# Conformer convolution module: depthwise convolution tile by tile, with each tile's layer norm and output projection put between

## Chip, cores and metric

One Trainium2 chip, 8 cores, each running the same program on its own data (one prompt of 2048 rows and 16 of the 128 sample rows). The time of a run is the device time of the slowest core in microseconds (us).

## The reference

A two-layer trunk. Layer 0 is a state-space and gated-MLP mixer, layer 1 a Conformer convolution module; each is followed by a residual layer norm, a ConvFFN and another residual layer norm. The part that the change touches, layer 1's mixer, cut to what matters:

```python
def _odd_mixer(x, cache, w_in, conv_w, conv_b, ln_g, ln_b, w_out):
    z = x @ w_in
    g = z[..., :D_C] * jax.nn.sigmoid(z[..., D_C:])          # D_C = 1024
    h, new_cache = _causal_dwconv(g, cache, conv_w, conv_b)  # 31 taps per channel
    h = jax.nn.silu(_layer_norm(h, ln_g, ln_b))
    return h @ w_out, new_cache
...
        xp = _layer_norm(ALPHA * xp + mp, ln_mix_g[l], ln_mix_b[l])
        xs = _layer_norm(ALPHA * xs + ms, ln_mix_g[l], ln_mix_b[l])
```

Prompts start from zeros in the convolution; each sample row is one new token whose 30 preceding rows come from a cache. The new caches are outputs too.

## The kernel before

**Layout and passes.** Activations lie with channels on the 128 partitions and positions along the free dimension; 1024 channels are 8 groups. The 2048 positions of a prompt are worked in two passes of 1024, `st` 0 and 1, and in each pass all four parts follow one another (`mixer_even`, `ffn`, `mixer_odd`, `ffn`). `tiles_of(st)` gives the tiles of a pass: two of 512 positions (ti 0 and 1), and in `st` 1 a third of the 16 sample rows (ti 2). `X32` is the residual stream in float32, `XB` its bfloat16 copy, which the next part reads.

**What sets the order.** There is no scheduler. `KB.op` and `KB.dma` append to one program, which is then cut into one instruction stream per engine, in the order in which the Python code emitted it; an engine waits at an instruction until the semaphores of its producers are there. PSUM has eight banks of 128x512, given out in turn by `bank()`. POOL carries the weight loads (they cast float32 to bfloat16), into three weight slots used in turn (`load_w2`, `load_wm`); SP carries the other transfers. In the convolution module neither of the two has anything else to do.

**mixer_odd.** First the gated input projection: for four pairs of channel groups, two products per group and tile on PE, Sigmoid on ACT, the multiply on DVE into `GB` (bfloat16, with 30 columns of the past in front). Then the depthwise convolution: per channel group `ct` DVE builds 31 diagonal 128x128 matrices (`dg`, one tensor_tensor of 128x3968, two buffers in turn), and per tile PE sums 31 matmuls, one per tap, over shifted views of `GB`; ACT evicts the bank with the bias into `H32` (float32). The 16 sample rows take another way: DVE multiplies the cache `CC` with the taps (`CT`), reduces it (`RED`), adds the new row's term, and ACT adds the bias. `CT` and `RED` have one buffer each. In `st` 1 the new caches are then transposed on PE, copied by ACT and stored.

After the convolution `HB` (bfloat16) is allocated over the temporary buffers, all tiles go through `ln_feat` with Silu, and `out_proj` loads the two halves of `w_out_c` and goes through the tiles: 8 banks of 8 matmuls each, a scalar_tensor_tensor on DVE that adds the bank to ALPHA times `X32`, and the residual layer norm of that tile.

**ln_feat** (one tile, 8 channel groups) works in four steps. ACT casts and squares each group (two buffers each), and PE sums both over the partitions with a matrix of 1/1024 into the banks `bm` and `be`. ACT squares the mean, DVE subtracts and clips, ACT takes Sqrt, DVE the reciprocal. DVE subtracts `bm` and multiplies by the reciprocal, per group. ACT applies gain, bias and function; the residual norm writes `X32` and then casts to `XB`:

```python
    for k in range(nk):
        CP("act", rb[:, :n], src(k), [src_b(k)], [rbb])
        MM(bm[:, :n], ones, rb[:, :n], k == 0, k == nk - 1, [rbb, b_ones_c], [bmb])
        ACT(sq[:, :n], src(k), AF.Square, [src_b(k)], [sqb])
        MM(be[:, :n], ones, sq[:, :n], k == 0, k == nk - 1, [sqb, b_ones_c], [beb])
...
    for k in range(nk):
        TT("dve", t1[:, :n], src(k), bm[:, :n], ALU.subtract, [src_b(k), bmb], [t1b])
        TT("dve", t2[:, :n], t1[:, :n], rs[:, :n], ALU.mult, [t1b, rsb], [t2b])
        ACT(dstb(k), t2[:, :n], func, [t2b, b_pcol], [dstb_b(k)], bias=bcol(k), scale=gcol(k))
```

**Lines of the trace.** Operations are recorded at the helpers: L420 is every bfloat16 matmul (`MM`), L423 every transpose, L426 every tensor_tensor (`TT`), L429 every scalar_tensor_tensor (`STT`), L435 tensor_scalar, L443 `ACT`, L447 `CP`, L627 the reciprocal, L116 every DMA. So rows are told apart by shape and place.

Of the kernel before, what the change touches and what calls it, by code (L numbers as in the profile page):

```python
# [10 lines left out]
ALU = mybir.AluOpType  # L11
AF = mybir.ActivationFunctionType
AX = mybir.AxisListType

ENGS = ("pe", "act", "dve", "pool", "sp")
ALPHA = (2.0 * 2) ** 0.25
# [3 lines left out]
NS = 16  # L20
# [269 lines left out]
PC = {}  # L290
# [105 lines left out]
def build_program(stages=("me", "f0", "mo", "f1")):  # L396
    nc = bass.Bass("TRN2", target_bir_lowering=False)
    kb = KB(nc)
    D = {}
# [14 lines left out]
    def bank():  # L414
        i = bank_rr[0]
        bank_rr[0] = (i + 1) % 8
        return banks[i][:, :], bank_buf[i]

    def MM(out, lhsT, rhs, start, stop, reads, writes):
        kb.op("pe", lambda e: e.matmul(out, lhsT, rhs, start=start, stop=stop), reads, writes)  # L420
# [4 lines left out]
    def TT(eng, out, a, b, op, reads, writes):  # L425
        kb.op(eng, lambda e: e.tensor_tensor(out, a, b, op), reads, writes)  # L426

    def STT(out, a, s, b, op0, op1, reads, writes):
        kb.op("dve", lambda e: e.scalar_tensor_tensor(out, a, s, b, op0, op1), reads, writes)  # L429
# [7 lines left out]
    def ACT(out, in_, func, reads, writes, bias=None, scale=None):  # L437
        kw = {}
        if bias is not None:
            kw["bias"] = bias  # L440
        if scale is not None:
            kw["scale"] = scale
        kb.op("act", lambda e: e.activation(out, in_, func, **kw), reads, writes)  # L443
# [11 lines left out]
    X32, rX32 = AR.f32([128, 8, NCOL])  # L455
# [11 lines left out]
    identb, r_ = AR.bf16([128, 128]); b_identb = nbuf(r_)  # L467
    ones_c, r_ = AR.bf16([128, 128]); b_ones_c = nbuf(r_)
    pcol, r_ = AR.f32([128, PC["n"]]); b_pcol = nbuf(r_)
# [22 lines left out]
    x32b = [[Buf("x32_%d_%d" % (k, t)) for t in range(3)] for k in range(8)]  # L492
# [6 lines left out]
    def colP(off):  # L499
        return pcol[:, off:off + 1]  # L500
# [52 lines left out]
    def wb_of(chunks, k):  # L553
        return chunks[k // 8]

    def tiles_of(st):
        t = [(0, 512, 0), (512, 512, 1)]
        if st == 1:
            t.append((1024, NS, 2))
        return t  # L560
# [234 lines left out]
    def mixer_odd(st):  # L795
        m0 = AR.mark()
        W = D["w_in_c"]
        GB, rGB = AR.bf16([128, 8, 30 + NCOL])
        gbb_ = [[nbuf(rGB) for _ in range(3)] for _ in range(8)]
        b_gbh = [nbuf(rGB) for _ in range(8)]  # L800
        H32, rH = AR.f32([128, 8, NCOL])
        h32b = [[nbuf(rH) for _ in range(3)] for _ in range(8)]
        SGT = [AR.f32([128, 512]) for _ in range(2)]
        SGT = [(a, nbuf(r)) for a, r in SGT]
        DG = [AR.bf16([128, 31, 128]) for _ in range(2)]
        DG = [(a, nbuf(r)) for a, r in DG]
        rr = [0]
        m_tmp = AR.mark()
        if st == 1:
            G32T, r_ = AR.f32([128, 8, 30]); b_G32T = nbuf(r_)  # L810
            GS32, r_ = AR.f32([128, 8, NS]); b_GS32 = nbuf(r_)
            CC, r_ = AR.f32([128, 8, NS * 30]); b_CC = nbuf(r_)
            CT, r_ = AR.f32([128, NS * 30]); b_CT = nbuf(r_)
            RED, r_ = AR.f32([128, NS]); b_RED = nbuf(r_)
            for q in range(4):
                load_rows_T(D["ccc"][q * 120:(q + 1) * 120, :], 120, 1024,
                            lambda k0, nk, q=q: [("act", CC[:, k0:k0 + nk, q * 120:(q + 1) * 120], [b_CC])], None)
        for ct in range(8):
            CP("act", GB[:, ct, 0:30], halo_g[:, ct, :], [b_halo_g], [b_gbh[ct]])
        for un in range(4):  # L820
            sv, (ach, bch) = load_wm([(W[:, un * 256:(un + 1) * 256], 256), (W[:, 1024 + un * 256:1024 + (un + 1) * 256], 256)], 8)
            for (c0, n, ti) in tiles_of(st):
                for j in range(2):
                    ct = un * 2 + j
                    ab, abb = bank()
                    for k in range(8):
                        MM(ab[:, :n], sv[:, k, j * 128:(j + 1) * 128], XB[:, k, c0:c0 + n], k == 0, k == 7,
                           [ach, xbb[k][ti]], [abb])
                    bb_, bbb = bank()
                    for k in range(8):  # L830
                        MM(bb_[:, :n], sv[:, k, 256 + j * 128:256 + (j + 1) * 128], XB[:, k, c0:c0 + n], k == 0, k == 7,
                           [bch, xbb[k][ti]], [bbb])
                    i = rr[0]
                    rr[0] = (i + 1) % 2
                    sgt, sgtb = SGT[i]
                    ACT(sgt[:, :n], bb_[:, :n], AF.Sigmoid, [bbb], [sgtb])
                    if ti < 2:
                        TT("dve", GB[:, ct, 30 + c0:30 + c0 + n], ab[:, :n], sgt[:, :n], ALU.mult, [abb, sgtb],
                           [gbb_[ct][ti]])
                        if st == 1 and ti == 1:  # L840
                            TT("dve", G32T[:, ct, :], ab[:, n - 30:n], sgt[:, n - 30:n], ALU.mult, [abb, sgtb],
                               [b_G32T])
                    else:
                        TT("dve", GS32[:, ct, :], ab[:, :n], sgt[:, :n], ALU.mult, [abb, sgtb], [b_GS32])
        if st == 0:
            for ct in range(8):
                CP("act", halo_g[:, ct, :], GB[:, ct, 1024:1054], [gbb_[ct][1]], [b_halo_g])
        cw = PC["convcw"]
        for ct in range(8):
            i = rr[0]  # L850
            rr[0] = (i + 1) % 2
            dg, dgb = DG[i]
            wtap = pcol[:, cw + ct:cw + ct + 31 * 8:8]
            TT("dve", dg, identb.unsqueeze(1).to_broadcast([128, 31, 128]), wtap.unsqueeze(2).to_broadcast([128, 31, 128]),
               ALU.mult, [b_identb, b_pcol], [dgb])
            for (c0, n, ti) in tiles_of(st):
                if ti < 2:
                    bk, bb = bank()
                    rd = [dgb, b_gbh[ct], gbb_[ct][0]] + ([gbb_[ct][1]] if ti == 1 else [])
                    for k in range(31):  # L860
                        MM(bk[:, :n], dg[:, k, :], GB[:, ct, c0 + k:c0 + k + n], k == 0, k == 30, rd, [bb])
                    ACT(H32[:, ct, c0:c0 + n], bk[:, :n], AF.Identity, [bb, b_pcol], [h32b[ct][ti]],
                        bias=colP(PC["convcb"] + ct))
                else:
                    ccv = CC[:, ct, :].rearrange("p (s k) -> p s k", k=30)
                    wrow = pcol[:, cw + ct:cw + ct + 30 * 8:8]
                    TT("dve", CT.rearrange("p (s k) -> p s k", k=30), ccv, wrow.unsqueeze(1).to_broadcast([128, NS, 30]),
                       ALU.mult, [b_CC, b_pcol], [b_CT])
                    kb.op("dve", lambda e: e.tensor_reduce(RED, CT.rearrange("p (s k) -> p s k", k=30), AX.X, ALU.add),
                          [b_CT], [b_RED])  # L870
                    STT(RED, GS32[:, ct, :], colP(cw + 30 * 8 + ct), RED, ALU.mult, ALU.add, [b_GS32, b_RED, b_pcol],
                        [b_RED])
                    ACT(H32[:, ct, c0:c0 + n], RED, AF.Identity, [b_RED, b_pcol], [h32b[ct][ti]],
                        bias=colP(PC["convcb"] + ct))
        if st == 1:
            store_rows_T(lambda k: G32T[:, k, :], lambda k: [b_G32T], 30, 1024, D["ccp"][:, :])
            ccs_v = D["ccs"].rearrange("(s k) c -> s k c", k=30)
            ccc_v = D["ccc"].rearrange("(s k) c -> s k c", k=30)
            kb.dma("sp", ccs_v[:, 0:29, :], ccc_v[:, 1:30, :])
            store_rows_T(lambda k: GS32[:, k, :], lambda k: [b_GS32], NS, 1024, ccs_v[:, 29, :])  # L880
        AR.release(m_tmp)
        HB, rHB = AR.bf16([128, 8, NCOL])
        hbb = [[nbuf(rHB) for _ in range(3)] for _ in range(8)]
        for (c0, n, ti) in tiles_of(st):
            ln_feat(n, 8, lambda k: H32[:, k, c0:c0 + n], lambda k: h32b[k][ti],
                    lambda k: colP(PC["lncg"] + k), lambda k: colP(PC["lncb"] + k),
                    None, None, lambda k: HB[:, k, c0:c0 + n], lambda k: hbb[k][ti], func=AF.Silu)
        out_proj(st, D["w_out_c"], lambda k, c0, n: HB[:, k, c0:c0 + n], lambda k, ti: hbb[k][ti], 1)
        AR.release(m0)

    def mixer_even(st, pre_s5_hook=None):
# [478 lines left out]
```

How the kernel before makes its waits and increments, by code:

```python
        def run(e, items):  # L186
            for it in items:
                if it[0] == "w":
                    e.wait_ge(it[1], it[2])
                elif it[0] == "d":
                    it[1](e).then_inc(it[2], 16)
                else:
                    ins = it[1](e)
                    if it[2] is not None:
                        ins.then_inc(it[2], 1)
```

## Time and profile before

| | us |
|---|---|
| median of 3 runs (lowest, highest) | 3019.59 (3003.35, 3089.16) |
| the profiled execution, its own time | 2998.15 |
| its span on the slowest core, first to last instruction | 2996.6 |
| spans of the eight cores | 2981.4 to 2996.6 |
| PE, DVE, ACT, POOL busy in that span | 2038.0, 1567.5, 1056.4, 435.6 |
| convolution, st 0, first matmul to last | 857.83 to 967.42 |
| convolution, st 1, first matmul to last | 2358.09 to 2468.47 |

Times inside the program are microseconds from the start of the profiled execution's span on the slowest core. A row of a timeline gives start, duration, engine, line, operation, output and input, count, and in brackets the engine's idle time before it with what ended it. Matmuls are pipelined, and their ends are modelled. A few matmul records are missing from the trace.

### The profile page before, as it was taken

The page shows a single profiled execution, that of the slowest core. Times are in us where ns is not written, and L with a number is a line of the kernel's source. Part 1 is how long each engine was busy: PE and PEld are TensorE (multiplying, and loading weights), DVE is VectorE, ACT ScalarE, POOL GpSimd, SP SyncE. Part 2 cuts the span into 40 slices and gives each one's busy share as a digit, 9 for nine tenths or more (in the row PEclk, how much of TensorE's full clock was granted, in tenths as well). Part 3 has the DMA queues.
Part 4 walks back from the last instruction along what each step waited for, and adds up shares of the span by engine and source line. Part 5 has one row for each costly group of instructions (what it writes and reads, how often), then busy time and mean ns, then how long its engine had stood idle before and what let it go on. Part 6 is the DMA issues. An engine that isn't in the chain of part 4 may idle for free.

```text
span 2996.6 us, 34562 instructions; the slowest of 8 cores (2981.4 to 2996.6 us)
## 1 busy us (share of the span) xinstructions
PE 2038.0 (68%) x11090; PEld 1012.8 (34%) x11090; DVE 1567.5 (52%) x2410; ACT 1056.4 (35%) x2101; POOL 435.6 (15%) x504
## 2 busy tenths in 40 slices
PE   5333347998899589884524337698596994698685
PEld 2133233343344134431313334244243441243233
DVE  2689965563332566436389981655233434555322
ACT  1111125553311665422201224654224116744324
POOL 1033210014100000140022310001130000001130
PEclk7755568999899799897756666799897996798897
DMA  6100033469820044694200013236894200234793
GB/s 132 48 1 1 1 71 57 52 72 113 89 43 1 10 53 58 98 114 72 82 17 1 1 31 82 29 43 81 54 113 67 43 2 27 34 43 52 46 110 80
DMA packets 330202, 158.89 MB, mean 53 GB/s; under 512 B 198907, under 2 KB 320795, under 8 KB 329353
## 3 DMA queue, kind: packets, MB, share of 16 engines
q0 software_dynamic: 307648, 118.51, 36.7%
q1 hardware_dynamic: 22377, 38.16, 4.5%
q8 instruction: 94, 1.54, 0.2%
q14 instruction: 83, 0.68, 0.1%
HBM read 265.77 MB, written 11.62 MB: 93 GB/s over the span
## 4 chain that ended last, share of the span: by engine, by line
PE 31%; DVE 27%; issue 16%; ACT 12%; DMA 11%; POOL 2%; DVEq 1%; ACTq 0%; SPq 0%; POOLq 0%
PE bank L420 29%; DVE arena L426 15%; DVE arena L429 7%; DMA arena<-ffn_w_down 7%; ACT arena L443 6%; ACT arena L447 5%; PE bank L423 2%; DVE arena L627 2%; DMA arena<-xp 2%; ACT L443 1%; POOL arena L426 1%; DVE arena L435 1%; DVEq L189 1%; DMA yp<-arena 1%; POOL arena L116 1%
## 5 line engine op out<-in xcount | busy, mean ns | idle before, releaser
L420 PE MATMUL bank<-arena 128*128 128x512 bf16 (+2 forms) x10412 | 1912.8, 340 | 731.2 <-DVE arena L426 393.3
L420 PEld LDWEIGHTS bank<-arena 128*128 128x128 bf16 x10412 | 908.8, 105 | 1734.4 <-issue 1018.2
L443 ACT ACTIVATE arena<-arena 128x512 f32<-128x512 f32 (+5 forms) x682 | 402.7, 592 | 518.3 <-DVE arena L429 341.6
L426 DVE TENSOR_TENSOR arena<-arena 128x512 bf16<-128x512 f32 (+6 forms) x780 | 474.6, 643 | 195.0 <-ACT arena L443 73.0
L426 DVE TENSOR_TENSOR arena<-bank,arena 128x512 f32<-128x512 f32 (+3 forms) x365 | 216.1, 647 | 340.1 <-ACT arena L443 285.9
L429 DVE SCALAR_TENSOR_TENSOR arena<-arena 128x512 f32<-128x512 f32 (+1 forms) x448 | 286.8, 640 | 123.0 <-ACT arena L443 60.6
L426 DVE TENSOR_TENSOR arena<-arena,bank 128x512 bf16<-128x512 f32 (+4 forms) x422 | 243.4, 577 | 187.3 <-ACT arena L443 142.1
L447 ACT CAST arena<-arena 128x512 bf16<-128x512 f32 (+2 forms) x355 | 189.5, 536 | 418.6 <-PE bank L420 275.6
L429 DVE SCALAR_TENSOR_TENSOR arena<-arena,bank 128x512 f32<-128x512 f32 (+1 forms) x160 | 86.8, 580 | 391.6 <-PE bank L420 391.6
L423 PE MATMUL bank<-arena 128*128 128x128 f32 (+5 forms) x678 | 128.1, 361 | 218.1 <-DVE arena L426 153.4
L443 ACT ACTIVATE arena<-bank,arena 128x512 f32<-128x512 f32 (+2 forms) x320 | 200.5, 627 | 211.4 <-PE bank L420 205.8
L443 ACT ACT_TABLE_LOAD x62 | 79.5, 1283 | 510.2 <-PE bank L420 443.0
L426 POOL TENSOR_TENSOR arena<-arena 128x512 f32<-128x512 f32 x128 | 158.2, 1269 | 504.1 <-DVE arena L426 503.9
L116 POOL DMA_DIRECT2D arena<-ffn_w_down x192 | 165.2, 871 | 415.6 <-PE bank L420 411.2
L116 POOL DMA_DIRECT2D arena<-ffn_w_gate x44 | 38.5, 876 | 1283.2 <-PE bank L420 1249.1
L447 ACT COPY arena<-bank 128x512 f32<-128x512 f32 (+5 forms) x330 | 166.6, 507 | 72.6 <-PE bank L423 52.0
L423 PEld LDWEIGHTS bank<-arena 128*128 128x128 f32 (+5 forms) x678 | 104.2, 188 | 239.6 <-issue 233.3
L1200 DVE TENSOR_TENSOR_SCAN arena<-arena 128x2048 f32<-128x2048 f32 x32 | 140.8, 4442 | 0.8 <-POOL arena L426 0.5
L627 DVE RECIPROCAL arena<-arena 128x512 f32<-128x512 f32 (+1 forms) x25 | 68.3, 2733 | 35.8 <-ACT arena L443 35.8
L447 ACT CAST arena<-bank 128x512 bf16<-128x512 f32 (+2 forms) x69 | 37.1, 562 | 110.5 <-PE bank L423 61.3
L443 ACT ACTIVATE arena<-bank 128x512 f32<-128x512 f32 (+2 forms) x82 | 42.7, 527 | 86.4 <-PE bank L420 79.8
L116 POOL DMA_DIRECT2D arena<-ffn_w_up x44 | 38.9, 883 | 0.0
(28 smaller groups left out, 142.4 us busy)
## 6 DMA issues: line engine op xcount, KB each, us to landing
arena<-ffn_w_down POOLq DMA_DIRECT2D x128, 256.0 KB, 9.8
arena<-ffn_w_gate POOLq DMA_DIRECT2D x44, 512.0 KB, 7.6
arena<-ffn_w_up POOLq DMA_DIRECT2D x44, 512.0 KB, 9.5
arena<-xp SPq DMA_DIRECT2D x32, 512.0 KB, 4.4
arena<-ffn_w_down POOLq DMA_DIRECT2D x64, 192.0 KB, 12.2
arena<-w_in_c POOLq DMA_DIRECT2D x16, 512.0 KB, 12.6
yp<-arena SPq DMA_DIRECT2D x16, 512.0 KB, 2.7
arena<-w_in_ab POOLq DMA_DIRECT2D x6, 1024.0 KB, 15.6
```

The costliest lines, as they stand in the source:

```text
L116: return e.dma_start(out=out, in_=in_, **kw)
L189: e.wait_ge(it[1], it[2])
L420: kb.op("pe", lambda e: e.matmul(out, lhsT, rhs, start=start, stop=stop), reads, writes)
L423: kb.op("pe", lambda e: e.transpose(out, in_, ident_ap), reads, writes)
L426: kb.op(eng, lambda e: e.tensor_tensor(out, a, b, op), reads, writes)
L429: kb.op("dve", lambda e: e.scalar_tensor_tensor(out, a, s, b, op0, op1), reads, writes)
L435: kb.op(eng, lambda e: e.tensor_scalar(out, a, s1, s2, op0, op1), reads, writes)
L443: kb.op("act", lambda e: e.activation(out, in_, func, **kw), reads, writes)
L447: kb.op("act", lambda e: e.copy(out, in_), reads, writes)
L627: kb.op("dve", lambda e: e.reciprocal(rs[:, :n], m2[:, :n]), [m2b], [rsb])
L1200: kb.op("dve", lambda e, flat=flat: e.tensor_tensor_scan(flat, RT.rearrange("p a b -> p (a b)"), flat, 0.0, ALU.mult, ALU.add), [b_RT, b_W ...
```

## The change

The convolution's loop over channel groups with the tiles inside becomes a loop over the two large tiles with the channel groups inside; the diagonal matrices are built again for the second tile. A new function `finish_tile` does for one tile the layer norm with Silu, the output projection and the residual layer norm (the body of `out_proj` is repeated in it). It is called for tile 0 after channel group 3 of tile 1, for tile 1 after its last channel group, and in `st` 1 for the sample tile at the end. The sample rows' convolution and the cache stores move ahead of the loop, and so do the two loads of `w_out_c`.

```diff
--- before.py
+++ after.py
@@ -846,33 +846,19 @@
             for ct in range(8):
                 CP("act", halo_g[:, ct, :], GB[:, ct, 1024:1054], [gbb_[ct][1]], [b_halo_g])
         cw = PC["convcw"]
-        for ct in range(8):
-            i = rr[0]
-            rr[0] = (i + 1) % 2
-            dg, dgb = DG[i]
-            wtap = pcol[:, cw + ct:cw + ct + 31 * 8:8]
-            TT("dve", dg, identb.unsqueeze(1).to_broadcast([128, 31, 128]), wtap.unsqueeze(2).to_broadcast([128, 31, 128]),
-               ALU.mult, [b_identb, b_pcol], [dgb])
-            for (c0, n, ti) in tiles_of(st):
-                if ti < 2:
-                    bk, bb = bank()
-                    rd = [dgb, b_gbh[ct], gbb_[ct][0]] + ([gbb_[ct][1]] if ti == 1 else [])
-                    for k in range(31):
-                        MM(bk[:, :n], dg[:, k, :], GB[:, ct, c0 + k:c0 + k + n], k == 0, k == 30, rd, [bb])
-                    ACT(H32[:, ct, c0:c0 + n], bk[:, :n], AF.Identity, [bb, b_pcol], [h32b[ct][ti]],
-                        bias=colP(PC["convcb"] + ct))
-                else:
-                    ccv = CC[:, ct, :].rearrange("p (s k) -> p s k", k=30)
-                    wrow = pcol[:, cw + ct:cw + ct + 30 * 8:8]
-                    TT("dve", CT.rearrange("p (s k) -> p s k", k=30), ccv, wrow.unsqueeze(1).to_broadcast([128, NS, 30]),
-                       ALU.mult, [b_CC, b_pcol], [b_CT])
-                    kb.op("dve", lambda e: e.tensor_reduce(RED, CT.rearrange("p (s k) -> p s k", k=30), AX.X, ALU.add),
-                          [b_CT], [b_RED])
-                    STT(RED, GS32[:, ct, :], colP(cw + 30 * 8 + ct), RED, ALU.mult, ALU.add, [b_GS32, b_RED, b_pcol],
-                        [b_RED])
-                    ACT(H32[:, ct, c0:c0 + n], RED, AF.Identity, [b_RED, b_pcol], [h32b[ct][ti]],
-                        bias=colP(PC["convcb"] + ct))
         if st == 1:
+            c0, n, ti = tiles_of(st)[2]
+            for ct in range(8):
+                ccv = CC[:, ct, :].rearrange("p (s k) -> p s k", k=30)
+                wrow = pcol[:, cw + ct:cw + ct + 30 * 8:8]
+                TT("dve", CT.rearrange("p (s k) -> p s k", k=30), ccv, wrow.unsqueeze(1).to_broadcast([128, NS, 30]),
+                   ALU.mult, [b_CC, b_pcol], [b_CT])
+                kb.op("dve", lambda e: e.tensor_reduce(RED, CT.rearrange("p (s k) -> p s k", k=30), AX.X, ALU.add),
+                      [b_CT], [b_RED])
+                STT(RED, GS32[:, ct, :], colP(cw + 30 * 8 + ct), RED, ALU.mult, ALU.add, [b_GS32, b_RED, b_pcol],
+                    [b_RED])
+                ACT(H32[:, ct, c0:c0 + n], RED, AF.Identity, [b_RED, b_pcol], [h32b[ct][ti]],
+                    bias=colP(PC["convcb"] + ct))
             store_rows_T(lambda k: G32T[:, k, :], lambda k: [b_G32T], 30, 1024, D["ccp"][:, :])
             ccs_v = D["ccs"].rearrange("(s k) c -> s k c", k=30)
             ccc_v = D["ccc"].rearrange("(s k) c -> s k c", k=30)
@@ -881,11 +867,46 @@
         AR.release(m_tmp)
         HB, rHB = AR.bf16([128, 8, NCOL])
         hbb = [[nbuf(rHB) for _ in range(3)] for _ in range(8)]
-        for (c0, n, ti) in tiles_of(st):
+        wblk = [load_w2(D["w_out_c"][:, blk * 512:(blk + 1) * 512], 8, 512) for blk in range(2)]
+
+        def finish_tile(c0, n, ti):
             ln_feat(n, 8, lambda k: H32[:, k, c0:c0 + n], lambda k: h32b[k][ti],
                     lambda k: colP(PC["lncg"] + k), lambda k: colP(PC["lncb"] + k),
                     None, None, lambda k: HB[:, k, c0:c0 + n], lambda k: hbb[k][ti], func=AF.Silu)
-        out_proj(st, D["w_out_c"], lambda k, c0, n: HB[:, k, c0:c0 + n], lambda k, ti: hbb[k][ti], 1)
+            for blk in range(2):
+                wv, wch = wblk[blk]
+                for m in range(4):
+                    bk, bb = bank()
+                    for k in range(8):
+                        MM(bk[:, :n], wv[:, k, m * 128:(m + 1) * 128], HB[:, k, c0:c0 + n], k == 0, k == 7,
+                           [wb_of(wch, k), hbb[k][ti]], [bb])
+                    km = blk * 4 + m
+                    STT(X32[:, km, c0:c0 + n], X32[:, km, c0:c0 + n], ALPHA, bk[:, :n], ALU.mult, ALU.add,
+                        [bb, x32b[km][ti]], [x32b[km][ti]])
+            residual_ln(st, 1, "mix", [(c0, n, ti)])
+
+        pending = None
+        for (c0, n, ti) in tiles_of(st)[:2]:
+            for ct in range(8):
+                i = rr[0]
+                rr[0] = (i + 1) % 2
+                dg, dgb = DG[i]
+                wtap = pcol[:, cw + ct:cw + ct + 31 * 8:8]
+                TT("dve", dg, identb.unsqueeze(1).to_broadcast([128, 31, 128]),
+                   wtap.unsqueeze(2).to_broadcast([128, 31, 128]), ALU.mult, [b_identb, b_pcol], [dgb])
+                bk, bb = bank()
+                rd = [dgb, b_gbh[ct], gbb_[ct][0]] + ([gbb_[ct][1]] if ti == 1 else [])
+                for k in range(31):
+                    MM(bk[:, :n], dg[:, k, :], GB[:, ct, c0 + k:c0 + k + n], k == 0, k == 30, rd, [bb])
+                ACT(H32[:, ct, c0:c0 + n], bk[:, :n], AF.Identity, [bb, b_pcol], [h32b[ct][ti]],
+                    bias=colP(PC["convcb"] + ct))
+                if ct == 3 and pending is not None:
+                    finish_tile(*pending)
+                    pending = None
+            pending = (c0, n, ti)
+        finish_tile(*pending)
+        if st == 1:
+            finish_tile(*tiles_of(st)[2])
         AR.release(m0)
 
     def mixer_even(st, pre_s5_hook=None):
```

## Rows read from the trace of the kernel before

**Rows 1.** The page, part 4: the chain that ended last, by engine
```profile
PE 31%; DVE 27%; issue 16%; ACT 12%; DMA 11%; POOL 2%; DVEq 1%; ACTq 0%; SPq 0%; POOLq 0%
```

**Rows 2.** Stages after the convolution: from:to, us, busy by engine (count), PEclk, DMA
```profile
967.50:1085.10 117.60, 69.38 (x247) 24.99 (x248) 68.67 (x92) 80.69 (x132) 3.50 (x4) 0.81 0.14 18
...
2468.50:2613.30 144.80, 70.88 (x336) 29.67 (x335) 74.80 (x138) 98.15 (x194) 3.50 (x4) 0.72 0.17 32
```

**Rows 3.** Timeline of PE, st 0: start, us, line, operation, count, idle before
```profile
857.83 109.59 PE L420 MATMUL bank<-arena 128*128 128x512 bf16 x496 [5.94 <-DVE arena L426]
```

**Rows 4.** Timeline of ACT, st 0
```profile
866.96 0.69 ACT L443 ACTIVATE arena<-bank,arena 128x512 f32<-128x512 f32 x1 [12.04 <-PE bank L420]
873.66 0.69 ACT L443 ACTIVATE arena<-bank,arena 128x512 f32<-128x512 f32 x1 [6.02 <-PE bank L420]
...
968.10 0.61 ACT L447 CAST arena<-arena 128x512 bf16<-128x512 f32 x1
...
995.70 0.81 ACT L443 ACTIVATE arena<-arena 128x512 bf16<-128x512 f32 x1 [0.65 <-DVE arena L426]
...
1084.03 0.62 ACT L447 CAST arena<-arena 128x512 bf16<-128x512 f32 x1
```

**Rows 5.** Groups by line and shape: busy us, mean ns, idle before
```profile
L443 ACT ACT_TABLE_LOAD x62 | 79.5, 1283 | 510.2 <-PE bank L420 443.0 <-DVE arena L426 38.2 <-DVE arena L435 17.8
...
L426 DVE TENSOR_TENSOR arena<-arena 128x3968 bf16<-128x3968 bf16 x16 | 68.5, 4287 | 57.4 <-PE bank L420 57.4
```

**Rows 6.** Timeline of PE, st 1
```profile
2358.09 110.38 PE L420 MATMUL bank<-arena 128*128 128x512 bf16 x496 [5.87 <-DVE arena L426]
...
2529.64 18.20 PE L420 MATMUL bank<-arena 128*128 128x16 bf16 x79 [0.26 <-ACT arena L447]
...
2601.19 0.57 PE L420 MATMUL bank<-arena 128*128 128x16 bf16 x16 [15.26 <-DVE arena L426]
```

**Rows 7.** Timeline of DVE, st 1
```profile
2353.67 5.22 DVE L426 TENSOR_TENSOR arena<-arena 128x3968 bf16<-128x3968 bf16 x2
...
2359.91 5.22 DVE L426 TENSOR_TENSOR arena<-arena 128x3968 bf16<-128x3968 bf16 x2
...
2547.08 0.69 DVE L429 SCALAR_TENSOR_TENSOR arena<-arena,bank 128x512 f32<-128x512 f32 x1 [1.04 <-PE bank L420]
2554.41 0.69 DVE L426 TENSOR_TENSOR arena<-bank,arena 128x512 f32<-128x512 f32 x1 [6.64 <-ACT arena L443]
...
2572.27 0.69 DVE L426 TENSOR_TENSOR arena<-arena 128x512 f32<-128x512 f32 x1 [0.17 <-DVE arena L426]
```

**Rows 8.** Timeline of ACT, st 1
```profile
2368.01 0.69 ACT L443 ACTIVATE arena<-bank,arena 128x512 f32<-128x512 f32 x1 [14.60 <-PE bank L420]
...
2375.30 0.30 ACT L443 ACTIVATE arena<-arena 128x16 f32<-128x16 f32 x1
...
2528.27 0.19 ACT L447 CAST arena<-arena 128x16 bf16<-128x16 f32 x1
...
2535.65 3.32 ACT L443 ACTIVATE arena<-arena 128x16 bf16<-128x16 f32 x8
...
2573.95 1.14 ACT L447 CAST arena<-arena 128x512 bf16<-128x512 f32 x2
...
2613.14 0.20 ACT L447 CAST arena<-arena 128x16 bf16<-128x16 f32 x1
```

**Rows 9.** Short stretches: from:to, us, busy by engine (count), PEclk, DMA
```profile
860.00:862.00 2.00, 2.00 (x6) 0.67 (x5) 1.89 (x1) 0.00 (x0) 0.00 (x0) 0.50 0.11 14
...
978.00:996.00 18.00, 0.00 (x0) 0.00 (x0) 14.04 (x18) 9.07 (x11) 0.00 (x0) 0.51 0.00 0
...
2532.00:2534.00 2.00, 2.00 (x6) 0.73 (x5) 0.31 (x3) 1.50 (x2) 0.00 (x0) 0.50 0.00 0
```

**Rows 10.** Timeline of POOL, st 0: DMA issues
```profile
838.62 0.88 POOL L116 DMA_DIRECT2D arena<-w_out_c  x1 [12.94 <-PE bank L420]
```

**Rows 11.** The page, part 6: DMA issues, KB each, us to landing
```profile
arena<-ffn_w_up POOLq DMA_DIRECT2D x44, 512.0 KB, 9.5
```

## The prediction

> **What bounds the kernel now.** I read the page first, then busy time by stage, then the order of time of each engine in the conv module's two passes (the sequence runs in two halves, st 0 and 1, and `mixer_odd` runs once in each).
>
> The chain that ended last is spread over PE, DVE, ACT and plain issue time [rows 1]; no engine bounds the whole, so the stage decides. The stretch after the convolution shows how: in 117.6 us of st 0 and 144.8 us of st 1 PE is busy 69 and 71 us, DVE 69 and 75, ACT 81 and 98 [rows 2]. Nothing is full: four layer norms of 512 columns stand one behind the other (LN of tile 0, LN of tile 1, residual LN of tile 0, of tile 1), and each hands its work between ACT and DVE. The convolution ahead of it is the opposite: 496 matmuls in 109.6 us, PE full [rows 3].
>
> So the question is whether the new order puts convolution under layer norm, or only cuts convolution and layer norm into more pieces. Each engine works its own queue in program order, so I follow the new order queue by queue with the durations of before.
>
> **Blocks.**
> - One convolution block (31 matmuls of one channel group and one tile): its evictions follow each other by 6.70 us (873.66 less 866.96) [rows 4].
> - Hand-over to the LN: from the last matmul (857.83 + 109.59) through its eviction to the LN's first cast at 968.10, 0.7 us [rows 3, 4].
> - LN with Silu: first cast 968.10, last Silu ends 995.70 + 0.81: 28.4 us [rows 4]. It loads ACT's table twice (Sqrt, Silu) at 1.28 us [rows 5]; where Sqrt is still loaded it is 27.1.
> - Output projection of one tile: 64 matmuls, of which seven can run as the rows come in; the last 57 wait for the last Silu: 57 x 0.216 (6.70 / 31) = 12.3 us.
> - Residual LN behind a projection: the one place where before shows it unoverlapped is st 1, tile 0. The last add of the projection begins at 2547.08, DVE's last multiply ends 2572.27 + 0.69 = 2572.96, ACT's last cast some 2574.5 [rows 7, 8]: 25.9 us until DVE is free, 27.5 until ACT is.
> - One diagonal weight tile: 4.29 us on DVE [rows 5], and some 0.15 until PE starts.
>
> **What the change moves.** (1) Weight tiles are built per tile instead of once: 16 more per program run of the module's two passes, 32 in all for 16. While PE works a 6.70 us block DVE builds the next but one in 4.29, two buffers: hidden, 0 us, as long as DVE has nothing else. If that cover went, each would cost 4.4.
>
> (2) `finish_tile(tile 0)` is emitted after block 3 of tile 1, and the weight tile of block 4 behind it. On ACT the LN's casts stand behind the eviction of block 3. On PE the LN's 16 matmuls, the projection and the residual's 16 stand ahead of block 4. On DVE the weight tile of block 4 stands behind every multiply of the residual LN. So blocks 4 to 7 begin only when tile 0 is finished on DVE: the four blocks cover nothing. What goes is the overlap of before, where projection 0 ran under LN 1 and projection 1 under residual LN 0.
>
> (3) PE idles about 20 us ahead of projection 0, block 4 and projection 1. After such a stretch (978 to 996) its granted clock reads 0.51, and after a restart it stays at the lower level, 1.2 GHz, for some us (0.50 at 860 to 862 and 2532 to 2534) [rows 9]. The price from rows: the first block of st 0 takes 866.96 - 857.83 = 9.13 instead of 6.70, 2.4 us more [rows 3, 4]; that of st 1 9.92, 3.2 more; projection 0 of st 1 spends about 15.8 us (18.20 less some 2.4 for LN matmuls ahead of it and behind it) on 64 matmuls, 1.9 more than 64 x 0.216 + 0.1 [rows 6]. I take 2.5 for each of the three restarts; bounds 0 and 3.2 (not below 0: nothing here runs faster after idling).
> The Trainium skill, page "TensorE: Matmul & The Clock Gate", part 1, warns of this price's use: "For modeling, the ramp penalty is <1% of a typical kernel span; don't fit to a specific cold count." Taken so, the six restarts are left out; that is rival A below.
>
> (4) In st 1 the sample tile's convolution on DVE, before spread between weight tiles under PE's work, now stands whole ahead of the first weight tile. One unit is 0.93 (5.22 - 4.29) plus 1.02 (2358.89 to 2359.91) = 1.95 us [rows 7]: 8 x 1.95 = 15.6 us before PE can start. ACT's read of RED (0.30 [rows 8]) ends under the next multiply; if it did not, it and a hand-over of about 0.1 would add 0.4 to each, 19 in all. Lower end 15.6: the chain is DVE's own. The row stores move from behind the convolution to under this wait: the 2.3 us between convolution and LN in st 1 fall away.
>
> (5) Sample tile's LN and projection come after tile 1's residual LN instead of ahead of it, and their little projection after both: computed below. The weight loads of `w_out_c` are emitted earlier, but on POOL's queue nothing stands between, and before they were already issued at 838.62, waiting only for the weight slot [rows 10]: 0. SP's queue: only the stores move, which nobody waits for.
>
> **The sum, st 0.** 857.83 + 2.4 + 12 x 6.70 = 940.6, block 3 of tile 1 done. LN 0: +0.7 + 28.4 = 969.7. Projection 0: +12.3 + 2.5 = 984.5. Residual LN until DVE is free, weight tile: +25.9 + 4.4 = 1014.8. Blocks 4 to 7: +2.5 + 26.8 = 1044.1. LN 1 (Sqrt still loaded): +0.7 + 27.1 = 1071.9. Projection 1: +14.8 = 1086.7. Residual LN until ACT is free for the FFN: +27.5 = 1114.2. Before: last cast 1084.03 + 0.62 = 1084.65 [rows 4]. Difference +29.6 us.
>
> **St 1.** Start 2358.09 + 15.6 = 2373.7; +3.2 + 80.4 = 2457.3; then the same 0.7 + 28.4 + 14.8 + 30.3 + 29.3 + 0.7 + 27.1 + 14.8 + 27.5 = 173.6: 2630.9. Sample LN: before 2528.27 to 2535.65 + 3.32, 10.7, less one table load 9.4: 2640.3. Its 64 narrow matmuls (16 take 0.57 [rows 6]): 2.5. Residual LN: before from 2601.76 to 2613.14 + 0.2 = 11.6 with a wait for ACT in it, one table load more, say 12: 2654.8. Before 2613.34 [rows 8]. Difference +41.5 us.
>
> Together +71.1 us. Table loads: the order changes, the count does not. The profiled execution took 2998.15 us: 3069.3, 2.4% more. The median of the runs shown is 3019.59, 21 above it, which gives 3090.7. I predict the middle, 3080. Its own range: 3055 to 3105 (restarts at 0.8 to 3.2, sample chain 15.6 to 19, either base).
>
> **Rivals.**
> A. Restarts cost nothing: the trickle of early matmuls wakes PE. For it: in before LN matmuls did precede full speed. Against: three rows with a price. -15: +56, 1.9%, 3054 to 3076: within 2%.
>
> B. The overlap works: blocks 4 to 7 run under residual LN 0. Place: DVE's queue at the weight tile of block 4. It decides for itself if that tile is ready when PE has done the residual's matmuls, 7.4 us behind the projection (2547.08 to the first subtraction of the statistics at 2554.41 [rows 7]), not 30.3. Saves 22.9 + 2.5 a pass: +71 - 51 = +20, 3018 to 3040, not slower by a measurable amount. Even all four blocks hidden beneath tile 0's finish gives -3 in st 0 and +9 in st 1, about +6; so over 2% faster needs something that no row shows. Against B: the weight tile is emitted behind 16 DVE operations that wait on the residual's statistics.
> The same page of the Trainium skill, "Architectural detail: the array is 16× 32×32, not 1× 128×128", calls ACT's and DVE's queues strict FIFO; by that B has no way.
>
> C. More goes late: in st 1 both output-projection slots come free only after the sample tile's small projection, at almost the same time, so the second and third FFN weight pairs (9.5 us to landing [rows 11]) are asked for at once and may not be there. Price up to one landing, +10, with restarts at 3.2 +4: +86, 3084 to 3106. For it: one FFN unit of a tile is 32 matmuls, only 7 us of PE. Against: between the sample's projection and the first FFN unit stands the sample's residual LN, some 5 us of PE's time, so the third pair has about 19.
>
> **Chances.** Forecast 0.70, A 0.17, B 0.06, C 0.07. About 2% (60 us) is what a measurement of this kernel can tell from no change. Of the forecast's 0.70 some 0.05 fall below that. Slower: 0.65 + 0.07 = 0.72. Same: 0.05 + 0.17 + 0.05 = 0.27. Faster 0.01. The range runs from B's upper end, 3040, to 3112.
>
> **What would show it.** Right: PE rows of 12 blocks, then 4; ahead of block 4 PE idle some 20 us or more, released by DVE's multiply line; 32 weight tiles at about 4.29; ACT's first FFN eviction some 256 us after the first convolution matmul in st 0 (227 before) and some 301 after the last GLU multiply in st 1 (260 before); 62 to 63 table loads. Granted clock 0.50 at each restart. Wrong: block 4's matmuls starting within 10 us of the residual's, or convolution blocks of over 7 us in mid-stream (weight tiles no longer hidden).

## The result and the profile after

The changed kernel takes 3078.23 us (median of 10 runs) against 3025.17 us (median of 10 runs) for the kernel before. The ratio is 1.0208, 95% interval 1.0174 to 1.0242: 52 to 73 us slower on some 3000, an interval with 2% inside it. The forecast was 3080 us.

Some runs had one die at a lower granted clock and a longer span; ratios leave them out, and where one profiled execution fell there, rows and stage times are taken from its other die.

The profiled execution of the kernel after took 3086.11 us, with a span of 3084.6 us on core 1 (the cores 3058.2 to 3084.6). First the by-form groups of the kernel after, busy us and mean ns, against [rows 5]:

```profile
L426 DVE TENSOR_TENSOR arena<-arena 128x3968 bf16<-128x3968 bf16 x32 | 137.0, 4290 | 68.4 <-PE bank L420 68.4
...
L443 ACT ACT_TABLE_LOAD x62 | 79.5, 1283 | 512.8 <-PE bank L420 445.1 <-DVE arena L426 38.6 <-DVE arena L435 17.8
```

Twice as many weight tiles at the same 4.29 us, and as many table loads as before. In the whole span ACT is now busy 1057.6 us (before 1056.4), PE 2058.3 (2038.0), and DVE 1640.3 (1567.5); the added weight tiles make up 68.5 of DVE's 72.8. So the operations did not become dearer; most of the time lies between them. The module's pass in st 0 by four stretches of the kernel after (from:to, us, busy by engine, PEclk, DMA), against [rows 2]: twelve blocks, tile 0's finish, four blocks, tile 1's finish.

```profile
852.50:934.70 82.20, 82.12 (x372) 36.36 (x372) 46.98 (x11) 7.56 (x11) 0.00 (x0) 0.98 0.09 10
934.70:1008.80 74.10, 31.06 (x96) 9.90 (x97) 39.31 (x48) 41.37 (x64) 0.00 (x0) 0.70 0.00 0
1008.80:1037.70 28.90, 28.85 (x124) 12.41 (x124) 12.65 (x3) 2.06 (x3) 0.00 (x0) 0.93 0.00 1
1037.70:1107.80 70.10, 43.12 (x150) 15.42 (x151) 34.97 (x46) 40.03 (x65) 3.50 (x4) 0.81 0.26 30
```

Convolution and tile finish still alternate: PE is full in the first and third stretch, and in the second and fourth no engine is busy for much over six tenths. A finish needs 70 to 74 us by itself. In the kernel before, both tiles' finishes together took 117.6 us [rows 2], because they overlapped each other.

The timeline of PE in st 0 of the kernel after (start, us, count, idle before and its releaser), against [rows 3]:

```profile
852.50 82.12 PE L420 MATMUL bank<-arena 128*128 128x512 bf16 x372 [5.94 <-DVE arena L426]
...
954.85 1.29 PE L420 MATMUL bank<-arena 128*128 128x512 bf16 x2 [10.62 <-ACT arena L443]
...
963.87 15.48 PE L420 MATMUL bank<-arena 128*128 128x512 bf16 x61 [0.88 <-ACT arena L443]
...
1008.81 28.85 PE L420 MATMUL bank<-arena 128*128 128x512 bf16 x124 [23.16 <-DVE arena L426]
...
1065.62 15.80 PE L420 MATMUL bank<-arena 128*128 128x512 bf16 x61 [0.88 <-ACT arena L443]
```

372 matmuls are 12 blocks, 124 are 4. Ahead of the four stand 23.16 us of idle PE, released by DVE's multiply line: the weight tile. DVE's timeline in the same place shows the queue. The first row is a weight tile in mid-stream, which waits 2.41 us for a free buffer and is hidden. In the second, x3 is the residual LN's last multiply and, directly behind it, the weight tiles of blocks 4 and 5:

```profile
867.70 4.29 DVE L426 TENSOR_TENSOR arena<-arena 128x3968 bf16<-128x3968 bf16 x1 [2.41 <-PE bank L420]
...
1003.77 9.10 DVE L426 TENSOR_TENSOR arena<-arena 128x512 f32<-128x512 f32 x3 [0.53 <-ACT arena L443]
```

ACT's last cast of the module in st 0 of the kernel after, against the last row of [rows 4], which began at 1084.03 with the convolution at 857.83:

```profile
1107.18 0.62 ACT L447 CAST arena<-arena 128x512 bf16<-128x512 f32 x1
```

From first convolution matmul to its end: 1107.80 - 852.50 = 255.3 us, before 226.8: +28.5.

In st 1, DVE's timeline shows the last multiply of the gated projection, then the sample rows' chain (multiply, reduction, addition; the first two and the last of eight units), then the first two weight tiles:

```profile
2391.64 0.17 DVE L426 TENSOR_TENSOR arena<-bank,arena 128x16 f32<-128x16 f32 x1 [0.37 <-ACT arena L443]
2391.73 1.02 DVE L426 TENSOR_TENSOR arena<-arena 128x480 f32<-128x480 f32 x1
2392.86 0.65 DVE L856 TENSOR_REDUCE arena<-arena 128x16 f32<-128x480 f32 x1
2393.62 0.23 DVE L429 SCALAR_TENSOR_TENSOR arena<-arena 128x16 f32<-128x16 f32 x1
2393.78 1.02 DVE L426 TENSOR_TENSOR arena<-arena 128x480 f32<-128x480 f32 x1
2394.96 0.65 DVE L856 TENSOR_REDUCE arena<-arena 128x16 f32<-128x480 f32 x1 [0.17 <-DVE arena L426]
...
2406.35 1.01 DVE L426 TENSOR_TENSOR arena<-arena 128x480 f32<-128x480 f32 x1
2407.89 0.65 DVE L856 TENSOR_REDUCE arena<-arena 128x16 f32<-128x480 f32 x1 [0.52 <-DVE arena L426]
2408.65 0.23 DVE L429 SCALAR_TENSOR_TENSOR arena<-arena 128x16 f32<-128x16 f32 x1
2408.80 8.48 DVE L426 TENSOR_TENSOR arena<-arena 128x3968 bf16<-128x3968 bf16 x2
```

and PE waits for all of it (timeline of PE in st 1, against [rows 6], where the convolution waited 5.87):

```profile
2413.23 83.40 PE L420 MATMUL bank<-arena 128*128 128x512 bf16 x372 [19.99 <-DVE arena L426]
...
2525.87 16.12 PE L420 MATMUL bank<-arena 128*128 128x512 bf16 x61 [0.88 <-ACT arena L443]
...
2571.10 29.34 PE L420 MATMUL bank<-arena 128*128 128x512 bf16 x124 [22.80 <-DVE arena L426]
...
2628.41 16.05 PE L420 MATMUL bank<-arena 128*128 128x512 bf16 x61 [0.88 <-ACT arena L443]
```

In the kernel before, the same last multiply stands directly ahead of the first row of [rows 7]:

```profile
2353.57 0.17 DVE L426 TENSOR_TENSOR arena<-bank,arena 128x16 f32<-128x16 f32 x1 [0.37 <-ACT arena L443]
```

ACT's last cast of st 1 in the kernel after, against the last row of [rows 8]:

```profile
2692.78 0.20 ACT L447 CAST arena<-arena 128x16 bf16<-128x16 f32 x1
```

It ends at 2692.98, 301.3 us behind 2391.64; before, it was 259.8 (2613.34 - 2353.57): +41.6. Both passes together: +70.1 us.

The granted clock in short stretches of st 0 of the kernel after (PEclk is the third figure from the end), against [rows 9]:

```profile
944.30:954.80 10.50, 0.00 (x0) 0.00 (x0) 7.60 (x8) 4.20 (x6) 0.00 (x0) 0.67 0.00 0
954.80:963.80 9.00, 4.09 (x7) 0.73 (x7) 7.14 (x11) 5.49 (x7) 0.00 (x0) 0.50 0.00 1
964.00:966.00 2.00, 2.00 (x6) 0.65 (x5) 0.69 (x1) 0.66 (x2) 0.00 (x0) 0.50 0.00 0
966.00:968.00 2.00, 2.00 (x6) 0.72 (x5) 0.02 (x1) 0.49 (x1) 0.00 (x0) 0.50 0.00 0
968.00:970.00 2.00, 2.00 (x10) 0.93 (x9) 0.71 (x2) 1.15 (x2) 0.00 (x0) 0.94 0.00 0
...
1008.80:1010.80 2.00, 1.99 (x5) 0.72 (x6) 2.00 (x1) 0.00 (x0) 0.00 (x0) 0.50 0.00 0
```

The clock falls to its lower level, 1.2 GHz, in the wait for the LN, stays there through the seven scattered matmuls before 963.8, and rises only within the projection. The last row is the start of block 4, again at 0.50.

### The profile page after: what moved, and what is told of

Read it like the earlier page. It is cut to its first block, busy times and chain, and to the rows that moved or that the text cites. A ratio compares the mean times of both kernels' runs of the same rounds, so it can differ in the third digit from the quotient of the medians.

```text
span 3084.6 us, 34666 instructions; the slowest of 8 cores (3058.2 to 3084.6 us)
## 1 busy us (share of the span) xinstructions
PE 2058.3 (67%) x11090; PEld 1018.5 (33%) x11090; DVE 1640.3 (53%) x2426; ACT 1057.6 (34%) x2101; POOL 435.2 (14%) x504
## 4 chain that ended last, share of the span: by engine, by line
PE 30%; DVE 26%; issue 16%; ACT 13%; DMA 12%; POOL 2%; DVEq 1%; ACTq 0%; SPq 0%; POOLq 0%
PE bank L420 28%; DVE arena L426 14%; DVE arena L429 7%; DMA arena<-ffn_w_down 7%; ACT arena L443 6%; ACT arena L447 6%; DMA arena<-xp 2%; DVE arena L627 2%; PE bank L423 2%; ACT L443 1%; POOL arena L426 1%; DVE arena L435 1%; DMA arena<-ffn_w_up 1%; DMA yp<-arena 1%; DVEq L189 1%
## 5 line engine op out<-in xcount | busy, mean ns | idle before, releaser
L420 PE MATMUL bank<-arena 128*128 128x512 bf16 (+2 forms) x10412 | 1934.7, 342 | 788.7 <-DVE arena L426 415.0
L426 DVE TENSOR_TENSOR arena<-arena 128x512 bf16<-128x512 f32 (+7 forms) x796 | 543.8, 720 | 206.3 <-ACT arena L443 75.1
L426 DVE TENSOR_TENSOR arena<-arena,bank 128x512 bf16<-128x512 f32 (+4 forms) x422 | 243.6, 577 | 185.8 <-ACT arena L443 143.1
```

## The experiments

Stage times compare the kernels below: in st 0 from the start of the first convolution matmul to the start of the FFN's first full eviction (ACT's copy of a 128x512 bank), in st 1 from the start of the gated projection's last multiply to the same. Each was read on two or three cores. Ratios are against the kernel before, run beside each experiment.

| kernel | st 0, us | st 1, us |
|---|---|---|
| before | 227.0 to 227.3 | 261.1 |
| after | 255.8 to 257.0 | 301.7 to 302.8 |
| weight tiles early | 243.1 to 243.6 | 288.1 |
| samples spread | 255.9 to 256.9 | 284.7 to 285.7 |
| loops only | 227.2 to 229.1 | 259.7 to 260.8 |
| no split | 249.8 to 250.1 | 295.7 |
| PE awake | 249.9 to 250.1 | 294.7 to 295.5 |
| woven | 202.8 to 203.5 | 223.7 to 223.8 |

By this measure the change costs +29.3 and +41.2, by the middle of each range, 70.4 together. Over all eight cores of one execution the kernel before gives 227.0 to 229.1 and 259.7 to 261.1, so the measure resolves about 2 us, where the intervals of the whole program below are 16 us wide or more; the readings below rest on it.

**Weight tiles early.** The weight tiles of blocks 4 and 5 are emitted ahead of tile 0's finish:

```diff
                 if ct == 3 and pending is not None:
+                    early[4] = build_dg(4)
+                    early[5] = build_dg(5)
                     finish_tile(*pending)
```

> Changed kernel with one edit: the weight tiles of blocks 4 and 5 of tile 1 are built on DVE before tile 0 is finished, not after. If DVE's queue at that weight tile is what holds blocks 4 to 7 back, block 4 starts within 1 us of the residual's last statistics matmul instead of some 23 us later, blocks 4 and 5 (13.4 us) lie under the residual norm, and block 6 waits for its own weight tile some 10 us more: 13 us less in each pass, first convolution matmul to last cast 242 us in st 0 instead of 255.3, and the whole +43 us against before instead of +70 by the traces (about 1.4%). If something else held them back (ACT's evictions, a bank, the clock), nothing changes: 255 us and +70.

The stages shrink by 13 and 14 us. No ratio was had for this kernel. PE's timeline in st 0, core 0:

```profile
971.84 13.78 PE L420 MATMUL bank<-arena 128*128 128x512 bf16 x63 [0.15 <-ACT arena L443]
995.02 15.80 PE L420 MATMUL bank<-arena 128*128 128x512 bf16 x62 [9.39 <-DVE arena L426]
```

The first row is the residual LN's last matmul and 62 convolution matmuls: blocks 4 and 5 run directly behind it, without the gap and at full speed. Block 6 then waits 9.39 us, since its weight tile still stands behind the residual LN on DVE. So the gap ahead of block 4 came from DVE's order. Closing it gives back 13 and 14 us, since two blocks now run under the residual LN; most of the loss has another cause.

**Samples spread.** The loops of after, but one sample unit is emitted behind each block of tile 0, and the row stores behind tile 0:

```diff
+        for ct in range(8):
+            block(ct, *tiles_of(st)[0])
+            if st == 1:
+                sample_unit(ct)
```

> Changed kernel with one edit: the sample rows' convolution is again spread behind the weight tiles of tile 0, and the cache stores come behind tile 0's blocks. If the 17.2 us that DVE spends on it ahead of the first weight tile are on the path, st 1 (last multiply of the gated projection to the sample tile's last cast) falls from 301.3 to about 286 us: 17.2 less 1.9 for the transposes that now stand between blocks; st 0 stays at 255.3; the whole about 15 us faster than the changed kernel. If it was covered by something else, st 1 stays at 301.

St 0 is unchanged, st 1 17 us shorter; the ratio is 1.0157 (1.0097 to 1.0218). DVE's timeline in st 1, core 5, has weight tile and sample multiply in one row again, as in [rows 7], right behind the gated projection, whose last multiply began at 2364.07. Below it stand PE's rows of tile 0, of the stores' transposes and of the first four blocks of tile 1:

```profile
2364.16 5.22 DVE L426 TENSOR_TENSOR arena<-arena 128x3968 bf16<-128x3968 bf16 x2
...
2368.58 56.61 PE L420 MATMUL bank<-arena 128*128 128x512 bf16 x248 [5.87 <-DVE arena L426]
2425.03 1.91 PE L423 MATMUL bank<-arena 128*30 128x128 f32 x16
2426.78 26.98 PE L420 MATMUL bank<-arena 128*128 128x512 bf16 x124
```

The convolution starts 4.5 us behind that multiply, as before (2358.09 - 2353.57); in after it was 21.6 (2413.23 - 2391.64). So all of the chain was on the path, and nothing of it remains when it is spread. The 1.9 us of transposes that the expectation takes off are there. That the stage is shorter by 17 all the same comes in part from the restarts, which happen to be some 1.7 us shorter in this execution: the two projections and the four blocks of the cut take 15.28, 15.66 and 28.91 here, and 16.12, 16.05 and 29.34 in after.

**Loops only.** Weight tiles built per tile as in after, samples spread, everything behind the convolution as in before (all layer norms, then `out_proj`); shown against after:

```diff
-        def finish_tile(c0, n, ti):
...
+        for (c0, n, ti) in tiles_of(st):
             ln_feat(n, 8, lambda k: H32[:, k, c0:c0 + n], lambda k: h32b[k][ti],
...
+        out_proj(st, D["w_out_c"], lambda k, c0, n: HB[:, k, c0:c0 + n], lambda k, ti: hbb[k][ti], 1)
```

> Only the convolution's loops are exchanged (tile outside, channel group inside, 32 weight tiles instead of 16); sample rows, layer norms and projections as before. If the second building of the weight tiles is covered by 6.70 us of matmuls per block, this is the kernel before: 227 us in st 0 from the first convolution matmul to the last cast, 260 in st 1 from the last multiply, ratio 1.000. If it is not covered, up to 4.4 us for each of 16 more weight tiles: +70 us, and it alone would be the whole loss.

The ratio is 0.9992 (0.9965 to 1.0018), and over all eight cores the stages are those of before (227.0 to 229.1 and 259.4 to 260.8): the 16 additional weight tiles cost nothing measurable.

**No split.** Tile 0 is finished after all of tile 1's convolution, and tile by tile as in after:

```diff
-                if ct == 3 and pending is not None:
+                if ct == 7 and pending is not None:
```

> Changed kernel with tile 0 finished behind block 7 of tile 1 instead of block 3: no convolution between the two finishes, but still norm, projection, residual norm of one tile before the next begins. My working gives 109.6 + 0.7 + 28.4 + 14.8 + 27.5 + 27.1 + 14.8 + 27.5 = 250.4 us in st 0, 5 less than the changed kernel (weight tile 4.4 and one restart 2.5 fall away, ACT's last casts come on the path), and about 296 in st 1: about +60 against before. So most of the loss would be the order of the finishes, which gives up projection 0 under norm 1 and projection 1 under residual norm 0. If the split of the convolution itself is the loss, it falls by more than half, to +30 or less.

The stages are 6.5 and 6.6 us shorter than after, still 23 and 35 longer than before; the ratio is 1.0196 (1.0132 to 1.0259). PE's timeline in st 0, core 1:

```profile
852.37 109.17 PE L420 MATMUL bank<-arena 128*128 128x512 bf16 x496 [5.94 <-DVE arena L426]
...
1034.01 6.61 PE L420 MATMUL bank<-arena 128*128 128x512 bf16 x13 [21.08 <-ACT arena L447]
```

The convolution is whole, as in [rows 3], and yet most of the loss stays. The second row is LN 1, which begins only when tile 0 is finished. So the larger part is the order of the finishes, LN, projection and residual LN per tile, and not the cut in the convolution.

**PE awake.** The order of after, with matmuls that nobody reads added where PE idles, 86 and 80 behind the two LNs, 104 ahead of block 4:

```diff
+            if ti < 2:
+                filler(86 if ti == 0 else 80)
             for blk in range(2):
...
                     pending = None
+                    filler(104)
```

> Changed kernel with filler: matmuls of the ones matrix into a bank of their own, read by nobody, while PE would wait: 86 ahead of projection 0, 104 ahead of block 4, 80 ahead of projection 1, each ending about when the awaited operand comes. Nothing on the other engines changes. If the granted clock after the idle stretches is what makes projection 0, block 4 and projection 1 some 2.5 us longer each, the 61 matmuls behind the last Silu take 13.2 us instead of 15.5 to 16.1 and the four blocks 26.8 instead of 28.9 to 29.3: st 0 falls from 256 (first convolution matmul to the FFN's first eviction) to about 249, st 1 from 301 (last multiply to the same) to about 293, together 15 us. If the restarts cost nothing or the extra time has another cause, both stay.

The stages are 6.4 and 7.2 us shorter than after, 13.6 together. Short stretches of core 1 in st 0, a filled wait and block 4's start:

```profile
978.97:1002.40 23.43, 22.82 (x105) 10.19 (x105) 18.98 (x21) 13.50 (x19) 0.00 (x0) 1.00 0.00 1
1002.50:1006.00 3.50, 3.50 (x17) 1.59 (x18) 3.50 (x1) 0.00 (x0) 0.00 (x0) 1.00 0.00 0
```

With PE kept busy the granted clock reads 1.00, its upper level of 2.4 GHz, in both stretches, and block 4 starts at full speed, 17 matmuls in 3.5 us; in after, its first 2.0 us held 5 matmuls at 0.50. The waits themselves are as long as they were: from the end of projection 0's row of matmuls to block 4 it is 29.5 us in both kernels. The whole program's 1.0234 (1.0145 to 1.0324) can't tell this from after. The Trainium skill, page "TensorE: Matmul & The Clock Gate", part 1, puts the warm-up at under 1% of a typical kernel's span and advises against fitting a count of cold matmuls. The 13.6 us are 0.5% of some 3000, but they come from the six restarts that were filled here; what the clock costs in the rest of the program no run shows. In a comparison of two orders of the same work they can't be left out: they are as much as a fifth of the loss.

**Woven.** The version that does what an interleaving could: tile 0's LN goes between the taps of tile 1's blocks, and each further step of its finish between two blocks, in an order written out by hand, with four weight-tile buffers instead of two and PSUM banks of their own for the LN's sums (lines added to before):

```diff
+        ev = conv(6, 2, t1_, {6: [F[0]], 11: [F[1]], 16: [F[2]], 21: [F[3]], 26: [F[4]], 30: [F[5]]})
...
+        ev = conv(0, 0, t1_)
+        for k in range(4):
+            each(lns, "apply", k)()
...
+        ev = conv(2, 2, t1_, {4: [R[6]], 10: [R[7], lambda: stats_ab(res)]})
+        build(4, 0)
```

> A version by the same reasoning: tile 0's norm, projection and residual norm woven into tile 1's eight blocks at the grain of single matmuls. Two more weight-tile buffers keep groups 6 and 7 from tile 0, so blocks 1 to 4 of tile 1 wait for no DVE work behind the norm; banks are set apart for the statistics, and each residual statistics pair comes two banks behind its projection bank; the sample rows' norm, projection and residual norm go in lockstep with tile 0's. By blocks: tile 0's convolution 56 us, then about 73 in which PE (8 x 6.7 + 14 + 7 = 75) and the norm chain (68) run beside each other, then tile 1's finish at about 64: 195 to 205 us in st 0 (before 227, changed 256), 207 to 220 in st 1 (before 259, changed 301): 60 to 85 us faster than before, ratio 0.972 to 0.980. If the weave only moves the waits (DVE's weight tiles standing ahead of the norm, or PE's order making ACT's casts wait), st 0 stays at 227 or above.

The ratio is 0.9798 (0.9712 to 0.9884), 35 to 86 us faster than before; the stages are 24 and 37 us shorter than before, st 1 at 223.7 a little longer than the 207 to 220 expected. Two stretches of core 3 in st 0, the whole convolution with tile 0's finish in it, and tile 1's finish:

```profile
854.60:988.80 134.20, 130.85 (x592) 57.48 (x592) 89.32 (x59) 50.01 (x77) 0.00 (x0) 0.99 0.03 4
988.80:1056.50 67.70, 41.60 (x149) 15.29 (x150) 34.97 (x46) 41.02 (x65) 3.49 (x4) 0.79 0.25 31
```

PE is busy 97% of the first stretch, while DVE works 89 us and ACT 50 beside it. Tile 0's finish costs 134.2 less the 109.6 of the bare convolution [rows 3], 24.6 us, of which its own 96 matmuls at 0.216 are 20.7. Tile 1's finish has no convolution left to hide under.

## Why the prediction was right

Its sum in st 0 against the timeline of after, step by step:

| step | forecast, us | measured, us |
|---|---|---|
| 12 blocks | 82.8 | 82.1 |
| LN 0 | 29.1 | 29.3 (934.62 to 963.87) |
| projection 0, to its last addition | 14.8 | 14.7 (963.87 to 978.59) |
| residual LN on DVE, weight tile | 30.3 | 30.2 (978.59 to 1008.81) |
| blocks 4 to 7 | 29.3 | 28.9 |
| LN 1 | 27.8 | 28.0 (1037.66 to 1065.62) |
| projection 1 and residual LN | 42.3 | 42.2 (1065.62 to 1107.80) |

The step that decides is (2), in both of its parts. That blocks 4 to 7 cover nothing, because their weight tile stands behind the residual LN in DVE's queue, is confirmed by weight tiles early. That the overlap of the two finishes goes is confirmed by no split, and it is the larger part. What was lost splits by the stage times (no split less loops only less the sample chain; after less no split; after less samples spread) into: the order of the finishes 22 us in st 0 and 18 in st 1, the cut in the convolution 6.5 and 6.6, the sample chain 17. That these add to 70 follows from the way they are subtracted and shows nothing by itself; that the parts don't overlap is assumed.

Step (1), weight tiles at 0: right (loops only). Step (3), restarts at 2.5 in bounds of 0 to 3.2: block 4's four blocks take 28.85 and 29.34 for 26.8, so 2.05 and 2.54; the projections' 61 matmuls take 15.48, 16.12, 15.80 and 16.05 for 61 x 0.216 = 13.2, so 2.3 to 2.9. Together 15.3, and 13.6 come back when PE is kept awake. Step (4), the sample chain at 15.6 to 19: the 15.6 that went into the sum was too small by 1.5. The chain takes 17.1 (2391.73 to 2408.80). The forecast's unit of 1.95 takes off an overlap twice: 0.93 is what the multiply adds behind a weight tile that it overlaps by 0.09, but in the chain it takes its full 1.02, and its overlap with the addition ahead of it is already in the other 1.02. So the first unit is 2.05 (2391.73 to 2393.78), about 0.8 more for all eight. The next six take 2.10 each and the last 2.45 (2406.35 to 2408.80), because their reductions begin later behind the multiply: 0.17 us, in the last 0.52, where it is 0.11 in the first. Step (5): tile 1 ends in st 1 at 2671.12, and the sample tile's finish takes 21.9 us from there, 2.0 less than forecast. The two errors cancel by luck, and st 1 comes out at 301.3 for 301.1. Luck is also in the 2 us between 3080 and the median of 3078.23: 3080 is the middle of two bases 21 us apart. What was forecast is the difference.

Rival A (restarts cost nothing) falls with PE awake and with the granted clock of 0.50 through the seven scattered matmuls before projection 0 and in its first 4 us. Rival B (the overlap works) falls with the 23.16 us gap. The Trainium skill, page "TensorE: Matmul & The Clock Gate", "Architectural detail: the array is 16× 32×32, not 1× 128×128", calls DVE's queue strict FIFO; the row at 1003.77 agrees, with the weight tile directly behind the residual LN's last multiply. Rival C (weights late) was half right: in st 1 four FFN weight issues on POOL follow one another between 2682.06 and 2684.65, as it feared, but PE's waits for `ffn_w_up` and `ffn_w_gate` in the whole program are 2.9 and 1.5 us, against 1.8 and none before. The stage times end ahead of the place where its 10 us would fall; from there to the end of the span the cores take 376 to 391 us, before 378 to 387. It adds no 10.

The whole program lost 52 to 73 us, the two stages 70: the forecast's difference lies in the upper part of the interval.

## What to carry to other kernels

Moving a coarse piece of work into the middle of another overlapped nothing here, since each engine takes its instructions in the order of the program and the covering work needed an operand that was queued behind the piece: ask for each engine what stands between, and above all where the *producers* of the covering work are queued. Cutting a loop that fills one engine cost a restart of 2.05 and 2.54 us at the cuts, and finishing one tile before the next begins undid the overlap that equal stages of two tiles had, some 20 us a pass. The interleaving paid where it was fine, every step of the tile that waits emitted between two pieces that PE can run at once, with enough buffers for their operands ahead.

## What had not been expected of the hardware

In the sample chain the first reduction begins 0.11 us behind the end of its multiply, the next six 0.17 and the last 0.52; the profile puts this to the multiply itself. The later ones are those that also have to wait for ACT's read of the previous unit's result, though that had ended (2393.95 + 0.31 = 2394.26) well before the reduction at 2394.96. The same 0.17 stands before a layer norm multiply in [rows 7], at 2572.27. Where the additional 0.06 and 0.41 us come from was not tried. And through 9.0 us with seven scattered matmuls the granted clock read 0.50 throughout.
